# Weight halves, projections and copies change places in the two attentions of a three-block kernel

**Profiler page.** One profiled execution on the slowest core, in us unless ns is written; L12 is line 12 of the kernel. 1 busy time (PEld: TensorE's weight loads), 2 busy tenths in 40 slices (PEclk: granted clock), 3 DMA queues, 4 the chain that ended last, 5 costly groups with the idle time before them and its releaser, 6 DMA issues.

```text
span 1494.1 us, 25874 instructions
## 1 busy us (share of the span) xinstructions
PE 1405.5 (94%) x11094; PEld 1152.2 (77%) x11094; DVE 702.9 (47%) x1084; ACT 544.6 (36%) x852; POOL 20.4 (1%) x15
## 2 busy tenths in 40 slices
PE   6999998999999999999999978899999896999997
PEld 5899987979766656656665567789999785899996
DVE  5766885446521111111111166766565647566554
ACT  3555773145211111111111154554333446534342
POOL 0000003100000000000000000000000000000000
PEclk9999999899999999999999989999999998999999
DMA  9434423016779999999999981135455521255520
GB/s 394 178 137 169 175 108 114 2 57 273 316 296 424 425 426 424 427 423 427 424 427 423 426 359 53 67 145 211 169 194 185 211 85 43 104 206 188 191 84 29
DMA packets 31473, 351.98 MB, mean 236 GB/s; under 512 B 3088, under 2 KB 3344, under 8 KB 4880
## 3 DMA queue, kind: packets, MB, share of 16 engines
q1 hardware_dynamic: 31232, 349.49, 58.1%
q10 hardware_dynamic: 144, 1.05, 0.2%
HBM read 349.48 MB, written 1.05 MB: 235 GB/s over the span
## 4 chain that ended last, share of the span: by engine, by line
PE 78%; DVE 11%; ACT 5%; DMA 3%; issue 2%; DVEq 0%; ACTq 0%
PE psum L433 76%; DMA ring<-in_w 3%; DVE slot_lo L1776 2%; ACT pages L1192 2%; PE psum L523 1%; ACT mix_hi L1216 1%; DVE pages L2294 1%; ACT w_hi L1216 1%; DVE pages L1956 1%; PE psum L818 1%; DVE pages L2298 1%; DVE tiny L1724 1%; DVE pages L2327 0%; DVE pages L2389 0%; DVE pages L2297 0%
## 5 line engine op out<-in xcount | busy, mean ns | idle before, releaser
L433 PE MATMUL psum<-pages 64*64 64x64 f32 (+11 forms) x3280 | 320.0, 313 | 22.1 <-ACTq L1682 6.2
L433 PEld LDWEIGHTS psum<-pages 128*64 128x64 f32 (+4 forms) x3280 | 228.2, 154 | 98.8 <-issue 47.8
L433 PE MATMUL psum<-ring,pages 128*64 128x256 f32 (+1 forms) x1556 | 210.3, 423 | 4.0 <-DMA ring<-in_w 3.5
L433 PE MATMUL psum<-x_hi,gu_hi 128*128 128x256 f32 x704 | 199.7, 284 | 0.1
L433 PE MATMUL psum<-x_hi,gu_lo 128*128 128x256 f32 x704 | 199.2, 283 | 0.0
L433 PE MATMUL psum<-x_lo,gu_hi 128*128 128x256 f32 x704 | 199.2, 283 | 0.0
L433 PEld LDWEIGHTS psum<-ring,pages 128*64 128x64 f32 x1556 | 110.8, 137 | 89.0 <-issue 40.7
L1776 DVE TENSOR_TENSOR slot_lo<-ring,mix_hi 128x2048 fp32r<-128x2048 f32 x44 | 101.7, 2314 | 82.3 <-ACT mix_hi L1216 82.2
L433 PEld LDWEIGHTS psum<-x_hi,gu_hi 128*128 128x128 f32 x704 | 134.9, 192 | 2.2 <-DVE x_lo L1763 0.5
L433 PEld LDWEIGHTS psum<-x_lo,gu_hi 128*128 128x128 f32 x704 | 134.9, 192 | 1.6
L433 PEld LDWEIGHTS psum<-x_hi,gu_lo 128*128 128x128 f32 x704 | 134.9, 192 | 0.0
(11 more groups left out here) (227 smaller groups left out, 2211.2 us busy)
## 6 DMA issues: line engine op xcount, KB each, us to landing
ring<-in_w SPq DMA_DIRECT2D x58, 2048.0 KB, 24.9
pages<-in_w SPq DMA_DIRECT2D x38, 2048.0 KB, 25.2
ring<-in_ffn SPq DMA_DIRECT2D x44, 1536.0 KB, 6.2
ring<-in_w_in SPq DMA_DIRECT2D x16, 2048.0 KB, 8.4
ring<-in_e_in SPq DMA_DIRECT2D x3, 2048.0 KB, 38.1
ring<-in_w_pa SPq DMA_DIRECT2D x2, 2048.0 KB, 7.7
ring<-in_w_pb SPq DMA_DIRECT2D x2, 2048.0 KB, 8.0
ring<-in_w_o SPq DMA_DIRECT2D x2, 2048.0 KB, 7.3
```

The lines of the kernel that those rows point to most:

```text
L433: return pe.matmul(o, lhsT, rhs, start=start, stop=stop, skip_group_check=True)
```

**Old kernel.**

- time, median of 3 runs: 1495.36 us (1493.15 to 1495.52)
- profiled execution, its own time: 1495.94 us
- its span: 1494.1 us
- busy: PE, DVE, ACT: 1405.5, 702.9, 544.6 us
- early attention, 919 to 971 us: PE, DVE, ACT busy: 43.5, 38.4, 28.2 of 52 us
- late attention, 1213 to 1266 us: PE, DVE, ACT busy: 38.6, 37.1, 31.9 of 53 us

**Reference program.**

```python
def second_block(x, ...):            # x: 256 tokens x 1024, float32
    for layer in range(2):
        hn = _rmsnorm(h, attn_norm[layer])
        if layer % 2 == 0:           # "early": 8 latent heads (mla) + 8 dilated heads (dil)
            mix = _even_mixer(hn, e_w_in[i], e_q_norm[i], e_kv_norm[i], e_w_uq[i],
                              e_w_ukv[i], e_w_out[i], cos, sin, dil_slopes)
        else:                        # "late": 16 query heads, 2 key heads, window 128, sinks (swa)
            mix = _odd_mixer(hn, o_w_qkv[i], o_sinks[i], o_w_out[i], swa_slopes)
        h = h + mix
        h = h + _swiglu(_rmsnorm(h, ffn_norm[layer]), f_w_gate_up[layer], f_w_down[layer])
    return _rmsnorm(h, final_norm)
```

**Patch.** The key projection of the late attention is followed by the first query projection and then by the value projection. Three high halves (kB1 early, qS2 and qS3 late) are newly rounded ahead of the attention loops, where the page allows it with a longer or no look back (`behind`); for this qS3 goes to page 5 and the o_out halves swap pages 3 and 4. In both loops the copies of projections and the other high halves that stood between the exponentials and the copy of the transposes stand behind that copy, most at an earlier step; the steps of the low halves follow. The loops wait for the late values only where they are first used.

```diff
-            def split_chunk(item, c, high, done, size=CHUNK_SIZE):
+            def split_chunk(item, c, high, done, size=CHUNK_SIZE, behind=2):
...
             give(last, "kS")
+            w_kv = w
+            split_unit("qS0", ("o_in", 0), 0, page_high[6], x)
             o = take("vS")
...
             release(("o_kv", 0), "vS")
-            split_unit("qS0", ("o_in", 0), 0, page_high[6], x)
...
                 if i == 0:
-                    split_unit("qS1", ("o_in", 0), 1, page_high[3], x, bank=2)
+                    split_unit("qS1", ("o_in", 0), 1, page_high[3], x, bank=2, behind=None)
                 elif i < 3:
-                    split_unit("qS2", ("o_in", 1), 0, page_high[4], x, (i - 1,), 3)
+                    split_unit("qS2", ("o_in", 1), 0, page_high[4], x, (i - 1,), 3, behind=None)
                 elif i < 5:
-                    split_unit("qS3", ("o_in", 1), 1, page_high[3], x, (i - 3,), 2)
+                    split_unit("qS3", ("o_in", 1), 1, page_high[5], x, (i - 3,), 2, behind=4)
                 elif i >= 8:
-                    tokens_half("o_out", 0, ("o_out", 0), 0, page_high[4], y, split_ready(4), blocks=(i - 8,), banks=(2, 3))
-
-            pe.wait_ge(*V("kvS_ready", 2))
-            attend(heads, late_fill, {2 * n: ("qS_ready", n + 1) for n in range(4)}, {})
-            tokens_half("o_out", 0, ("o_out", 0), 1, page_high[3], y, split_ready(4))
+                    tokens_half("o_out", 0, ("o_out", 0), 0, page_high[3], y, split_ready(4), blocks=(i - 8,), banks=(2, 3), behind=3)
+
+            pe.wait_ge(*V("kvS_ready", 1))
+            attend(heads, late_fill, {2 * n: ("qS_ready", n + 1) for n in range(4)}, {0: ("kvS_ready", 2)})
+            tokens_half("o_out", 0, ("o_out", 0), 1, page_high[4], y, split_ready(4), behind=3)
...
-                    if highs[0] >= 2:
-                        done = split_pairs[highs[0] - 2][3]
+                    if behind and highs[0] >= behind:
+                        done = split_pairs[highs[0] - behind][3]
...
                         for h2 in range(2):
                             act_e.sem_inc(free[place[f"{sec}t{n}_{h2}"][0]], 1)
+                    behind(i)
...
             keys_out(0)
+            split_high(MIXER_PAIRS + 6)
...
             def early_between(i):
 
-                if i == 0:
-                    split_high(MIXER_PAIRS + 6)
-                elif i == 2:
+                if i in (6, 7):
+                    input_high(page_part[3], fm(9), early, blocks=(i - 6,))
+
+            def early_behind(i):
+
+                if i == 1:
                     heads_out("qB", 1, 0, DIL_SCALE)
-                    split_high(MIXER_PAIRS + 7)
-                elif i == 4:
+                elif i == 3:
                     keys_out(1)
-                    split_high(MIXER_PAIRS + 8)
-                elif i == 6:
-                    values_out(0)
-                    split_high(MIXER_PAIRS + 9)
...
-                elif i == 8:
-                    values_out(1)
-                    split_high(MIXER_PAIRS + 10)
...
+                elif i in (2, 4):
+                    split_high(MIXER_PAIRS + 6 + i // 2)
+                elif i in (5, 7):
+                    values_out((i - 5) // 2)
+                    split_high(MIXER_PAIRS + 9 + (i - 5) // 2)
...
-            act_e.sem_inc(S("kvS_ready"), 2)
-            split_high(MIXER_PAIRS + 15)
...
+            split_high(MIXER_PAIRS + 15)
+            v = await_full(act_e, "kS")
+            act(page(11)[:, 0:T], v[:, 0:T], ACT.Copy, "kS")
+            st.settle()
+            act_e.sem_inc(S("kvS_ready"), 1)
+            split_high(MIXER_PAIRS + 16)
             queries_out(0)
+            v = await_full(act_e, "vS")
+            act(page(11)[:, T:2 * T], v[:, 0:T], ACT.Copy, "vS")
+            st.settle()
+            act_e.sem_inc(S("kvS_ready"), 1)
+            split_high(MIXER_PAIRS + 17)
...
-                if i == 0:
-                    split_high(MIXER_PAIRS + 16)
-                    queries_out(1)
-                elif i == 1:
-                    split_high(MIXER_PAIRS + 17)
-                elif i == 3:
-                    queries_out(2)
-                    split_high(MIXER_PAIRS + 18)
-                elif i == 5:
-                    queries_out(3)
-                    split_high(MIXER_PAIRS + 19)
-                elif i in (6, 7):
+                if i in (6, 7):
                     input_high(page_part[8], fm(12), late, blocks=(i - 6,))
...
+            def late_behind(i):
+
+                if i in (0, 2, 4):
+                    queries_out(i // 2 + 1)
+                elif i in (1, 3):
+                    split_high(MIXER_PAIRS + 18 + i // 2)
...
-                for at, upto in ((0, 6), (2, 7), (4, 8), (6, 9), (8, 10)):
+                for at, upto in ((0, 6), (3, 7), (5, 8), (6, 9), (8, 10)):
...
-            split_low(MIXER_PAIRS + 15)
+            split_low(MIXER_PAIRS + 16)
...
-                for at, upto in ((0, 16), (1, 17), (3, 18), (5, 19)):
+                for at, upto in ((0, 17), (2, 18), (4, 19)):
```

More of the change, by code:

```diff
@@ L433, in mm, with split_unit @@
                 return pe.matmul(o, lhsT, rhs, start=start, stop=stop, skip_group_check=True)
-            def split_chunk(item, c, high, done, size=CHUNK_SIZE):
-                split_pairs.append((item, c, high, done, size))
+            def split_chunk(item, c, high, done, size=CHUNK_SIZE, behind=2):
+                split_pairs.append((item, c, high, done, size, behind))
                 pe.wait_ge(S("w_split"), len(split_pairs))
-            def split_unit(name, item, pair, high, x, halves=(0, 1), bank=None, ready=None):
+            def split_unit(name, item, pair, high, x, halves=(0, 1), bank=None, ready=None, behind=2):
                 if 0 in halves:
-                    split_chunk(item, pair, high, (name,))
+                    split_chunk(item, pair, high, (name,), CHUNK_SIZE, behind)
                     take(name, bank)
@@ L467, in _, with tokens_half @@
             halves_read = [0]
-            def tokens_half(part, i, item, c, high, x, ready=None, width=HALF, blocks=(0, 1), banks=(None, None)):
+            def tokens_half(part, i, item, c, high, x, ready=None, width=HALF, blocks=(0, 1), banks=(None, None), behind=2):
                 names = [f"{part}{NB * i + b}" for b in range(NB)]
@@ L475, in tokens_half @@
                         halves_read[0] += 1
-                    split_chunk(item, c, high, (names[-1],) if c else ("halves_read", halves_read[0]), size)
+                    split_chunk(item, c, high, (names[-1],) if c else ("halves_read", halves_read[0]), size, behind)
                 w = {"hi": high[:, 0:size].rearrange("p (k c) -> p k c", c=width),
@@ L1139, in _ @@
                     for n, (wp, xp) in enumerate(PARTS):
-                        last = mm(o[:, b * P:(b + 1) * P], x[xp][:, k, b * P:(b + 1) * P], w[wp][:, k, P:2 * P],
+                        last = mm(o[:, b * P:(b + 1) * P], x[xp][:, k, b * P:(b + 1) * P], w_kv[wp][:, k, P:2 * P],
                                   k == 0 and n == 0, k == KD - 1 and n == 2)
@@ L1153, in late_fill @@
                 if i == 0:
-                    split_unit("qS1", ("o_in", 0), 1, page_high[3], x, bank=2)
+                    split_unit("qS1", ("o_in", 0), 1, page_high[3], x, bank=2, behind=None)
                 elif i < 3:
-                    split_unit("qS2", ("o_in", 1), 0, page_high[4], x, (i - 1,), 3)
+                    split_unit("qS2", ("o_in", 1), 0, page_high[4], x, (i - 1,), 3, behind=None)
                 elif i < 5:
-                    split_unit("qS3", ("o_in", 1), 1, page_high[3], x, (i - 3,), 2)
+                    split_unit("qS3", ("o_in", 1), 1, page_high[5], x, (i - 3,), 2, behind=4)
                 elif i >= 8:
-                    tokens_half("o_out", 0, ("o_out", 0), 0, page_high[4], y, split_ready(4), blocks=(i - 8,), banks=(2, 3))
-            pe.wait_ge(*V("kvS_ready", 2))
-            attend(heads, late_fill, {2 * n: ("qS_ready", n + 1) for n in range(4)}, {})
-            tokens_half("o_out", 0, ("o_out", 0), 1, page_high[3], y, split_ready(4))
-            tokens_half("o_out", 1, ("o_out", 1), 0, page_high[4], y, banks=(0, 1))
+                    tokens_half("o_out", 0, ("o_out", 0), 0, page_high[3], y, split_ready(4), blocks=(i - 8,), banks=(2, 3), behind=3)
+            pe.wait_ge(*V("kvS_ready", 1))
+            attend(heads, late_fill, {2 * n: ("qS_ready", n + 1) for n in range(4)}, {0: ("kvS_ready", 2)})
+            tokens_half("o_out", 0, ("o_out", 0), 1, page_high[4], y, split_ready(4), behind=3)
+            tokens_half("o_out", 1, ("o_out", 1), 0, page_high[3], y, banks=(0, 1))
             for i in range(2):
                 turn_piece("ffn1", 2, i, 2 + i)
-            tokens_half("o_out", 1, ("o_out", 1), 1, page_high[3], y)
+            tokens_half("o_out", 1, ("o_out", 1), 1, page_high[4], y)
             ffn("ffn1", 1)
@@ L1206, in split_high @@
                 while highs[0] < count:
```

(60 more changed lines are left out.)

**Predicted.** The prediction took the hand-overs between TensorE, VectorE and ScalarE, with weight halves among them, to bound both attentions. Early 4 us and late 6 us gave 1495.4 - 4 - 6 = 1485.4, rounded up to 1486 us, 8 in 10 between 1480 and 1491.

**Outcome.** The kernel now needs 1.4% less time.

The kernel takes 1474.57 us (median of 4 runs, 1473.44 to 1474.86) against 1495.44 us before: ratio 0.9863, 95% interval 0.9846 to 0.9880.

A forecast was written before the change was run, and what follows sets the result against it.

The forecast's parts named there:

- the ring of hand-overs: Both attentions: hand-overs between TensorE, VectorE and ScalarE, with weight halves among them, set the pace; no engine is full.
- the early half and three late ones: High halves on the chain: one early, 1.81 us; three late, 1.81, 1.81 and 1.92 us.
- the early half made ahead: Early attention: high half made ahead of the loop, so VectorE's low half can start about 3.4 us sooner.
- the discount of the late gain: Late attention: only 6 us counted as gain, out of 14.4 us of TensorE's idle time.
- 7.8 us of halves on the late chain: Late attention: three high halves (1.81, 1.81, 1.92 us) and one low half (2.29 us) stand on the chain.
- 6.2 us of TensorE's waits for the query copies: Late attention: TensorE waits 6.2 us for settled query copies, which now come a step earlier.
- these savings overlap: Late attention: savings from halves and query copies overlap, and TensorE's own work fills part of what opens; 6 us counted.
- the 14.4 us of TensorE's idle time: Late attention: TensorE is busy 38.6 of 53 us; 6 us of the idle rest counted as gain.
- The sum: Late attention: three high halves and one low half on the chain, together 7.8 us.
- the remainder: Early attention: gain beyond the half made ahead, 0.6 us, held small since TensorE has only 8.5 us idle.
- the later high halves: Early attention: high halves moved behind the copy of the transposed probabilities, given 0.6 us more.
- The feared slower side: Early value projections: low halves a step later cost two fills up to 2.29 us each, about 1500 us; slower: 0.03.

**Why the prediction was right in its cause and wrong in its size.**

**The main cause is that VectorE no longer waits for ScalarE's high weight halves.** Before the change VectorE asked for each low half in the loop step in which ScalarE made its high half, behind that step's exponentials, and stood still until it came: 12.8 us in the late attention, 12.6 us in the early one. After it the high halves are made ahead of the loop or a step before the low ones, and the waits are 0.5 and 2.2 us. The late attention lost 12.1 us from the key projection to the low halves of its outputs, the early one 6.4 us in the same pair of profiles (about 7.6 us by the means of several). 11.8 of the 12.1 us lie in the late loop, from the start of VectorE's first maximum to the start of its eighth. With the copies and halves of the late loop in front of the copy of the transposes, two low halves put back into the step of their high halves brought 5.35 us of waits back and cost 5.06 us of the loop and 3.7 us of the time (1479.78 against 1476.12 us). Putting two high halves and a low one back into the late loop cost 7.2 us of that stretch, and the kernel took 1484.07 us. Putting one back into the early loop cost 3.9 us, and the kernel took 1480.41 us.

**Why the wait costs so much.** What stands behind the low half on VectorE is the maximum of the next pair, and its exponentials, division and transposes follow from that. Before the change TensorE had the scores of the third pair done at 1228.51 us. VectorE had been idle since 1226.52 us, but waited for the high half until 1229.28 us, made the low half, and began the maximum of the third pair only at 1231.49 us:

```profile
1227.58 0.93 PE L433 MATMUL psum<-pages 64*128 64x128 f32 x8
...
1229.28 2.29 DVE L1776 TENSOR_TENSOR slot_lo<-ring,w_hi 128x2048 fp32r<-128x2048 f32 x1 [2.76 <-ACT w_hi L1216]
```

The Trainium skill ("PSUM — Partial Sum Buffer", section "Engine vs sequencer instructions") calls the queues of ScalarE and VectorE strict FIFO. This trace agrees: the maximum, ready 0.77 us before the low half could start, did not pass it.

**The direction and the path were right.** The prediction named the ring of hand-overs, and the halves in it, as what sets the pace, and found the early half and three late ones on the chain of waits. It gave 3.4 us to the early half made ahead; put back alone it cost 3.9 us.

**The step that failed is the discount of the late gain.** The prediction listed 7.8 us of halves on the late chain and 6.2 us of TensorE's waits for the query copies, said that "these savings overlap", and counted 6 of the 14.4 us of TensorE's idle time. The late stretch gained 12.1 us. In the loop, the two high halves and the low half made ahead of it were worth about 6.4 us (first to third pair), and the later steps another 5.4 us (third to eighth pair). For these later steps overlap was the wrong relation. In the kernel before, the low halves of the output chunks made a step later alone shortened the loop from 47.54 to 46.13 us, by 1.4 us; the query copies made a step earlier alone, to 46.41 us, by 1.1 us. Either way a wait of TensorE of some 4.5 us stood, in the first kernel for the settled query copies, in the second for VectorE. With the query copies early, having the low halves a step behind their high halves was worth 5.1 us, 40.18 against 35.12 us. Two hand-overs that limit the same steps are no sum of two savings: either one alone is worth little. The two moves alone, together in the kernel before, were not run; the 5.4 us come with all moves of the change.

**The sum also lacked a row.** The prediction counted one low half on the late chain. There are two, the second behind the high half at 1227.45 us, so the halves on the chain are 10.1 us and not 7.8 us:

```profile
1229.28 2.29 DVE slot_lo L1776
```

**TensorE's idle time was no fair cap either.** In the 53 us of the late attention from 1213 to 1266 us before the change TensorE was busy 38.6 us at a mean granted clock of 0.88. After it the same 316 matmuls stand in 41.2 us and take 34.5 us at 1.00. So 7.8 us of the 11.8 us by which this part got shorter were idle time, and 4.0 us came out of the busy time, which the prediction had left as it was.

**The early gain was undersized at the remainder.** 0.6 us had been given to the later high halves, which move behind the copy of the transposes. Beside the half made ahead, 2.5 us are left in the pair of profiles, 3.5 us against the mean of the five profiles with the early code before. The wait for the high halves, 7.7 us with that one half put back, is 2.2 us with the change and 12.6 us before, which fits the low halves that come a step later; that they are the whole remainder was not shown. The granted clock over the early stretch, 0.95 before and 0.97 after, was not tested there as a cause.

**What was not the cause.** The new place of copies and halves behind the copy of the transposes: put back in front of it at the new steps, the late loop took 35.12 instead of 35.71 us, the late stretch 64.74 instead of 67.62 us, and the kernel 1476.12 us, which differs from 1474.57 us by less than the intervals. TensorE's clock by itself: with small unread products in its idle times the kernel before had the full clock through its late loop, which took 47.58 us as against 47.54 us. The feared slower side, low halves that come too late for the early fills, did not come: the early stretch got shorter with them. The new order of the late projections was not tried alone; TensorE's wait ahead of the first scores, 0.89 us before, is 0.7 us after.

**What to carry to other kernels.**

Where two engines make the two halves of one thing, let the second ask at least one loop step after the first was told to make it, not in the same step: the request blocks all that stands behind it on the second engine's queue. When a step has two late hand-overs, don't price either alone by its wait on the chain, and don't discount one for the other; look at what limits the step when both are gone: here the starts of successive pairs were about 4.1 us apart in steps without a half. Compare stretches of the trace between the same two instructions rather than spans: the early attention began 5.6 us later in one profile than in another, with identical code up to there.

**What the runs showed of the hardware that was not expected.**

In the late loop before the change TensorE's granted clock fell to its lower level (0.50, 1.2 of 2.4 GHz) at idle times of 1.93 and 4.09 us. The first idle time and the stretch after it, then the stretch after the second (window, its length, PE busy, PEld busy, DVE busy, ACT busy, POOL busy, granted clock, DMA share, GB/s):

```profile
1221.20:1223.00 1.80, 0.00 (x0) 0.00 (x0) 1.80 (x2) 0.00 (x0) 0.00 (x0) 1.00 0.92 266
1223.10:1226.00 2.90, 2.90 (x14) 2.90 (x15) 2.76 (x9) 0.79 (x3) 0.00 (x0) 0.50 0.86 364
...
1253.50:1257.70 4.20, 4.15 (x26) 2.95 (x26) 2.12 (x1) 1.91 (x1) 0.00 (x0) 0.57 0.00 0
```

At the lower level three products of 256 columns started every 0.64 us, at the full one every 0.36 us. Yet it cost this loop nothing, because VectorE's low halves, behind which each maximum stood, came no earlier with the full clock: 47.58 us at a granted clock of 1.00 against 47.54 us at 0.90. The Trainium skill ("TensorE: Matmul & The Clock Gate", section "What's actually happening") describes a gate with two states, 1.2 and 2.4 GHz, that goes by how busy the engine has been; the trace agrees with both levels.

Behind the loop, where TensorE is the one waited for, the lower level did cost time. Before the change 24 matmuls from 1267.64 us, begun at the lower level (0.60 from 1263 to 1268 us, 0.72 from 1268 to 1273 us), took 5.08 us, and 24 of the same shapes at the full clock 3.60 us:

```profile
1267.64 5.08 PE psum L433 x24
...
1273.53 3.60 PE psum L433 x24
```

After the change the first of the two still takes 4.84 us. In the run with copies and halves in front of the copy of the transposes it took 3.63 us. So a low clock in the profile was a loss only where TensorE was the one waited for.
